# Merging the four token transfers and the four output transfers of an expert block

## The edit

The load of a block becomes one transfer whose source is taken as quarter, row, column; the store likewise. The semaphores `x_in` and `y_out` then count 16 per block and not 64, and the head start of `y_out` goes from 64 to 16.

```diff
-        AHEAD = {"h_sb": 2, "hT_ps": 2, "y_ps": 1, "y_sb": 1, "y_out": 64}
+        AHEAD = {"h_sb": 2, "hT_ps": 2, "y_ps": 1, "y_sb": 1, "y_out": 16}
...
-                    pe.wait_ge(m["x_in"], 64 * b + 64)
+                    pe.wait_ge(m["x_in"], 16 * b + 16)
...
-                    for q in range(4):
-                        act.dma_start(ybuf[bass.ds(b * BLK, BLK), 256 * q:256 * q + 256], yblk[32 * q:32 * q + 32, :]).then_inc(m["y_out"], 16)
+                    act.dma_start(ybuf[bass.ds(b * BLK, BLK), :].rearrange("s (q n) -> q s n", q=4), yblk).then_inc(m["y_out"], 16)
...
-                    dve.wait_ge(m["y_out"], 64 * b + 64)
+                    dve.wait_ge(m["y_out"], 16 * b + 16)
...
                 def load_x(b):
-                    for q in range(4):
-                        pool.dma_start(xblk[32 * q:32 * q + 32, :], xbuf[bass.ds(b * BLK, BLK), 256 * q:256 * q + 256]).then_inc(m["x_in"], 16)
+                    pool.dma_start(xblk, xbuf[bass.ds(b * BLK, BLK), :].rearrange("s (q n) -> q s n", q=4)).then_inc(m["x_in"], 16)
...
-                pool.wait_ge(m["y_out"], 64 * total + 64)
-                pool.wait_ge(m["x_in"], 64 * total + 128)
+                pool.wait_ge(m["y_out"], 16 * total + 16)
+                pool.wait_ge(m["x_in"], 16 * total + 32)
```

## The program it belongs to

```python
def run_block(args):
    tok, e = args
    xb = h_pad[tok]                       # the tokens of one block, all of one expert
    return (jax.nn.silu(xb @ w1[e]) * (xb @ w3[e])) @ w2[e]
y = lax.map(run_block, (buf_tok.reshape(n_blocks, MOE_BLOCK), blk_expert)).reshape(P, D)
y = y * buf_w[:, None].astype(y.dtype)
return jnp.zeros((N + 1, D), y.dtype).at[buf_tok].add(y)[:N]
```

## The kernel as it stood

| what | value |
|---|---|
| time, median of 3 runs | 2461.34 us (2460.52 to 2463.8) |
| the profiled execution's own time | 2468.28 us |
| its span in the trace | 2466.7 us |
| TensorE busy | 2006.1 us, 81% of the span |
| VectorE, ScalarE, GpSimd busy | 461.5, 495.0, 170.5 us |
| chain of waits, share of `DMA units<-in_w` (expert weights) | 22% |
| TensorE waits for a load of tokens | 2 times, 46.8 us, one at the start of each expert stage |
| loads of tokens (L1445) | 260 issues of 32 KB, 5.1 us to landing |
| stores of outputs (L1050) | 244 issues of 32 KB, 5.2 us to landing |
| loads of expert weights (L406) | 96 issues of 4096 KB, 31.4 us to landing |

### One profiled run, no edit

One profiled execution on the slowest core, in us unless ns is written; L12 is line 12 of the kernel. 1 busy time (PEld: TensorE's weight loads), 2 busy tenths in 40 slices (PEclk: granted clock), 3 DMA queues, 4 the chain that ended last, 5 costly groups with the idle time before them and its releaser, 6 DMA issues.

```text
span 2466.7 us, 44469 instructions
## 1 busy us (share of the span) xinstructions
PE 2006.1 (81%) x18702; PEld 1096.3 (44%) x18702; DVE 461.5 (19%) x1180; ACT 495.0 (20%) x1017; POOL 170.5 (7%) x321
## 2 busy tenths in 40 slices
PE   6999999999994889988777499999997447764454
PEld 3444445544442544454444254445686323522222
DVE  3113224421023011100000421324303000000003
ACT  2043233320002111211111114324302101110011
POOL 0100000000001111111111100000000100100001
PEclk8999999999996999999888699999999778886787
DMA  9974210132315599699999655201264899999992
GB/s 345 313 251 149 91 54 15 35 137 85 119 68 222 208 367 351 237 402 365 403 401 401 183 182 195 76 35 69 103 239 167 322 405 404 404 404 405 405 400 73
DMA packets 211916, 585.21 MB, mean 237 GB/s; under 512 B 31868, under 2 KB 40116, under 8 KB 211796
## 3 DMA queue, kind: packets, MB, share of 16 engines
q1 hardware_dynamic: 163252, 495.40, 52.8%
q10 hardware_dynamic: 32512, 49.96, 5.8%
q0 software_dynamic: 16032, 38.05, 4.4%
HBM read 554.80 MB, written 32.27 MB: 238 GB/s over the span
## 4 chain that ended last, share of the span: by engine, by line
PE 61%; DMA 27%; SPq 4%; DVE 3%; issue 2%; ACT 1%; POOL 1%; ACTq 0%; DVEq 0%; POOLq 0%
DMA units<-in_w 22%; PE ps L482 19%; PE ps L485 13%; PE ps L763 8%; PE ps L774 4%; SPq L406 4%; PE ps L464 3%; PE ps L767 2%; PE ps L494 2%; DMA units<-in_w_ada 2%; PE ps L524 2%; PE ps L582 2%; PE ps L541 2%; DMA units<-in_w_in 1%; PE ps L599 1%
## 5 line engine op out<-in xcount | busy, mean ns | idle before, releaser
L763 PE MATMUL ps<-units 128*32 128x256 f32 x6528 | 418.0, 414 | 211.3 <-DMA units<-in_w 206.8
L482 PE MATMUL ps<-units 128*128 128x512 f32 (+1 forms) x1408 | 476.6, 501 | 13.8 <-ACT units L926 8.2
L763 PEld LDWEIGHTS ps<-units 128*32 128x32 f32 x6528 | 218.2, 119 | 388.0 <-issue 271.6
L485 PE MATMUL ps<-units 128*128 128x512 f32 x800 | 376.7, 611 | 7.5 <-DMA units<-in_w_in 7.5
L482 PEld LDWEIGHTS ps<-units 128*128 128x128 f32 x1408 | 269.5, 192 | 218.7 <-issue 192.9
L774 PE MATMUL ps<-units 128*32 128x256 f32 x3904 | 254.6, 389 | 26.6 <-DMA units<-in_w 26.5
L464 PE MATMUL ps<-constants,units 128*128 128x128 f32 x748 | 152.7, 314 | 104.6 <-DMA units<-dispatched 46.8
L485 PEld LDWEIGHTS ps<-units 128*128 128x128 f32 x800 | 145.2, 192 | 180.7 <-issue 170.0
L464 PEld LDWEIGHTS ps<-constants,units 128*128 128x128 f32 x748 | 94.8, 153 | 228.2 <-issue 141.1
L1445 POOL DMA_DIRECT2D units<-dispatched x260 | 129.2, 498 | 965.1 <-PE ps L464 910.9
L1364 DVE TENSOR_TENSOR units<-units,ps 128x128 f32<-128x128 f32 x122 | 35.2, 288 | 730.6 <-ACT units L1041 730.6
(11 more groups left out here) (165 smaller groups left out, 1191.5 us busy)
## 6 DMA issues: line engine op xcount, KB each, us to landing
units<-in_w SPq DMA_DIRECT2D x96, 4096.0 KB, 31.4
units<-in_w_in SPq DMA_DIRECT2D x26, 2048.0 KB, 8.0
units<-in_w_ada ACTq DMA_DIRECT2D x20, 2048.0 KB, 10.3
units<-dispatched POOLq DMA_DIRECT2D x260, 32.0 KB, 5.1
units<-in_w_ada SPq DMA_DIRECT2D x4, 2048.0 KB, 18.2
units<-in_w_bo_gla SPq DMA_DIRECT2D x4, 2048.0 KB, 8.9
units<-in_w_out SPq DMA_DIRECT2D x4, 2048.0 KB, 8.1
expert_out<-units ACTq DMA_DIRECT2D x244, 32.0 KB, 5.2
```

Source lines behind the costliest of these rows:

```text
L482: mm = nc.tensor.matmul(ps[:, i, 0:N], w[:, k, i * P:(i + 1) * P], src[:, k, 0:N], start=(k == 0), stop=(k == kk - 1), skip_group_check=True)
L485: mm = nc.tensor.matmul(ps[:, BANK[cix, i], :], hT[:, k, i * P:(i + 1) * P], w[:, k, :], start=(k == 0), stop=(k == kk - 1), skip_group_ch ...
L763: mm = nc.tensor.matmul(dst[:, 0:2 * P].rearrange("s (a n) -> s a n", a=2), x_, W[:, a:b + 1:b - a, c0:c0 + P], start=(k == 0), stop=(k == ...
```

## Timing with the edit

Run time went up by 2.5%.

The changed kernel takes 2523.48 us (2518.29 to 2526.6, median of 4 runs) against 2461.19 us: a ratio of 1.0249, 95% interval 1.0227 to 1.0271. It is slower by 62.3 us; the forecast was 2456.7 us.

The account below looks back on a forecast made before the run. The prediction took the expert weight stream, and TensorE itself in other stretches, to bound the expert stage. Savings of 1.2 us at the start and 1.1 us at the end per layer summed to 4.6 us: 2456.7 us, range 2449 to 2461.5.

Parts of the forecast that it names:

- Merging matters at a stage's two ends alone: Expert stages: TensorE waits for tokens only at the two stage starts, so nothing was counted for the blocks in between.
- widened its range downwards: Expert stages: fewer transfers could let the weight stream run a few microseconds shorter; the range went down to 2449 us.
- Bytes and pieces of 1 KB stay as they are: Token loads and output stores between the stage's ends: merging leaves bytes and piece size unchanged; nothing counted there.
- One issue should cost what the zero fill of 128 partitions does, 0.53 us: Load issue at a stage's start: one of 128 rows about 0.53 us, where one of 32 rows takes 0.50 us.
- The two ends, 2 x (1.2 + 1.1) = 4.6 us gained: Both layers' expert stages: 1.2 us saved at the start by the merged load, about 1.1 us at the end by the store.
- The 0.3 us that each term gives back for the larger transfer: Each stage end: an estimated 0.3 us is lost again, since one transfer carries four times the bytes.
- The rival: Expert stages: worse spread over DMA engines, tokens late by 0.3 us for each of 61 blocks, 2475 us; slower: 0.09.

Follow-up runs that it names:

- order16: Against the changed kernel: load and store still one transfer each, but in layer 1 the 128 pieces go in memory order, outermost dimension 128; 2484.71 us.
- store_two: Against the kernel before the change: a block's store in two transfers of 64 partitions, outermost dimension 2, the four loads kept; 2575.52 us, ratio 1.0477.
- store_one: Against the kernel before the change: only the four stores of a block merged into one transfer, the four loads kept; 2483.52 us, ratio 1.0097.
- store_pool: Against the kernel before the change: the store merged into one transfer and issued by GpSimd, not ScalarE, the four loads kept; 2474.62 us, ratio 1.0068.

## Looking back

### Why the prediction was wrong

**The main cause.** The view that merges the four transfers has 4 as its outermost dimension, and by the author's reading of the counts a block's 128 KB then moves on 4 of the 16 DMA engines, where each of the four transfers before (32 rows outermost) used all 16. The kernel took 2523.48 us and not 2461.19. For the store the count is 4 completion packets a block in place of 64, and more than 4 data packets at once for 0.4% of their time and not 18%. For the load it is 4 completions where ScalarE issued it; on GpSimd's queue it wrote 16 with 4 outermost and with 128, but more than 4 of its data packets were at once in flight for 0.3% of their time and not 31%. The expert weights set the pace and ran beside these transfers, and they came late: in layer 1 their 16 shares ended 10.3 us apart and not 4.5, and the two expert stages grew from 571.0 and 494.0 us to 599.6 and 518.1 us, which is the whole difference of the spans. With load and store still one transfer each, but the 128 pieces in memory order so that 128 is outermost, layer 1's stage took 488.0 us. (That variant leaves out the regrouping by quarters that a right result of layer 1 would need; its instructions and bytes are the same.)

**Two costs, one of each transfer.** With the store merged alone the kernel lost 22.9 us: the 16 shares of a weight matrix ended 10 to 11 us apart and not 4.5, and four of the shares came with the next matrix. With the store split over two transfers of two completions each, two shares did, and the loss was 114.9 us. With the merged store issued by GpSimd the shares ended 4.6 us apart and the loss was 15.8 us. With the load merged alone it lost 30.6 us, with hardly any such lag (5.1 us), but the weight packets slowed while the tokens were in flight, on average from 0.164 to 0.211 us for 3.8 us a block (before: 0.182 us for 2.9 us). The sum of the two, 53.5 us, is most of the 62.3 us.

**"Merging matters at a stage's two ends alone": the step that failed.** It was true that TensorE never waited for a block's tokens in between, and it doesn't after the change either. But the price of a small transfer was taken from who waits for it, and not from what it does to the stream that runs on the same engines. The 61 blocks between the ends cost what the prediction had set to nothing, about 0.9 us each, 52.7 us in all. It had even widened its range downwards, as fewer transfers might let the weight stream run shorter; the waits for weights grew by 26.5 us in layer 1 and 23.3 us in layer 0.

**"Bytes and pieces of 1 KB stay as they are".** That holds for the store, as the 7808 packets of 1 KB on its queue show in both kernels. The load's data went as 64 packets of 2 KB a block before and as 32 of 4 KB after. How either is spread doesn't follow from it: the same 128 pieces of 1 KB came with 64 completions a block from ScalarE's queue, and with 4 and 16.

**"One issue should cost what the zero fill of 128 partitions does, 0.53 us".** It took 0.68 us. The zero fill has 128 outermost; the load with 128 outermost took 0.54 us.

**The two ends, 2 x (1.2 + 1.1) = 4.6 us gained.** They became a loss: layer 0's first transpose came 9.10 us after the issue of its load and not 7.33, and after the last store GpSimd went on after 3.55 us and not 3.05; over all four ends the loss was 4.7 us. Where the transfers had 128 outermost, in layer 1, it was 5.76 us where before it was 7.27 us there, and 1.86 us where it was 3.05: gains of 1.5 and 1.2 us, close to the forecast terms. The 0.3 us that each term gives back for the larger transfer was an estimate that stands in no row; what the runs showed in layer 1 is that one load with 128 outermost landed 5.3 us after its issue, and each of the four before 5.1 us after its own (medians). So the terms for the ends fell with the spread, and came out about right where 128 was outermost.

**The rival.** The prediction named this very way to end slower, a worse spread over the DMA engines, but had the tokens land too late for TensorE, at 2475 us, and gave slower 9%. The tokens did land later, 7.8 us after a block's first issue and not 6.5, and TensorE still never waited for them within a stage. What the runs tie the loss to stands in the diff: the outermost dimension goes from 32 to 4. Worse spread deserved a larger chance than 9%, and the weight stream, not the tokens' arrival, as the victim.

**What stays open.** Why the merged load slows the weight packets, and of more than four engines, while the merged store doesn't, isn't settled. It isn't GpSimd's queue alone, for with the load issued by ScalarE the packets were slow too (0.217 us at the slowest). It isn't the size of the load's packets either: 1 KB on ScalarE's queue and 4 KB on GpSimd's, and 4 KB still with the effect nearly gone. With memory order and 128 outermost the effect nearly vanished (0.169 us), but that run changed both the addresses and the number of engines. No run has the load in two transfers, so for the load the number of engines is not told apart from the number of transfers. That a fixed set of engines makes the lag, and not the smaller packets of ScalarE's queue on any four, is argued from the counts of late shares, and no trace names an engine. The two costs alone also leave some 9 us of the 62.3 unnamed, with intervals of about 5 us to either side on each of the three differences.

### What to carry to other kernels

Before merging transfers, look at the outermost dimension on both sides of the new access pattern, and count the completion packets of ScalarE's queue afterwards: 16, 4 or 2 of them per transfer told the three spreads of a store apart here, where GpSimd's queue wrote 16 for a merged load of either shape. Where a large stream sets the pace, as the weights did here, a small transfer can cost by making that stream late, even if nobody waits for the transfer itself: the stores with 4 completions each cost 22.9 us. Saving issues gained nothing here on an engine that was not waited for; the 83 us less of GpSimd's time did not keep the kernel from being 62.3 us slower.

### What the runs showed of the hardware

- Beside the weight stream of layer 1, the packets of one block's stores (128 KB) were in flight for 2.0 us as one transfer that wrote 16 completions (order16), 2.7 us as four transfers of 16 (before), 6.4 us as one of 4 (after), and 12.5 us as two of 2 (store_two). The first of these was in memory order, the others in pieces 4 KB apart.
- With 4 outermost and not 128, an issue took longer on both queues: 0.68 (after) against 0.54 us (order16) for the load on GpSimd, 0.56 (after) against 0.34 us (order16) for the store on ScalarE, with the same 128 pieces of 1 KB.
- A store that wrote 4 completions on ScalarE's queue left 4 of a weight matrix's 16 completions to come with the next matrix (after, store_one), stores that wrote 2 left 2 (store_two), and those that wrote 16 none (before, order16). Exactly 4 weight packets were in flight for 9.5 and 9.3 us of layer 1's stage in the first two, exactly 2 for 18.9 us in the third; before it was 0.2 and 1.1 us.
- On GpSimd's queue a merged load with 4 outermost had 96 packets of 16 bytes beside its data (after); with 128 outermost it had none (order16). A merged store with 4 outermost had the 96 too (store_pool).
- While a load of 128 KB was in flight, 0.3 us worth of the stream at about 400 GB/s, all queues together moved 255 to 296 GB/s for some 3.5 us (after, 2337.5 to 2341 us). With 128 outermost and in memory order no half microsecond of the like stretch fell below 377 GB/s (order16).
